# Encoder trunk in split single precision: ScalarE, VectorE and TensorE queues of the gated stages written in another order

## The chip, the cores and the metric

The kernel runs on one core of one Trainium2 chip. The metric is device time in microseconds of one execution. Times are given as the median of three executions of the kernel before; the profile is of one execution.

## The reference, cut to what matters

Two sequences of 256 tokens (512 columns in all) go through a trunk of two layers with model width 1024. Layer 0 mixes with a Mamba-2 SSD scan and latent attention, layer 1 with gated linear attention (GLA). After each mixer comes a convolutional FFN, which is where most of the change lies:

```python
def dwconv_centred(x, w, b):      # depthwise, 3 taps along the sequence, plus bias
    ...
def conv_ffn(h, w_in, conv_w, conv_b, w_out):
    u = dwconv_centred(jnp.einsum('bsd,df->bsf', h, w_in), conv_w, conv_b)
    gate, up = jnp.split(u, 2, axis=-1)
    return jnp.einsum('bsf,fd->bsd', jax.nn.gelu(gate, approximate=True) * up, w_out)

def trunk(x, p):
    for layer in range(DEPTH):
        h = rmsnorm(x, ...)
        m = ssd_mla_mixer(h, ...) if layer % 2 == 0 else gla_mixer(h, ...)
        x = x + rmsnorm(m, ...)
        h = rmsnorm(x, ...)
        x = x + rmsnorm(conv_ffn(h, ...), ...)
```

The FFN's inner width is 2816 for the gate and for the up half, that is 22 chunks of 128 features each. The SSD mixer's step sizes are `dt = softplus(dt_raw + dt_bias)`, and their product with `-exp(a_log)` is summed along the sequence.

## The kernel before, in words

**Layout.** Features lie on the partitions, the 512 tokens of both sequences on the free axis. Every large product takes weights in blocks of 128 output features: block `f` is up to 8 tiles of 128x128, one for each 128 input features. All blocks of the program stand in one list (`STREAM`, `BLOCKS`): `hin` 24 blocks, `mla` 8, `hout` 16, `fin0` 44, `fout0` 24, `gin` 25, `gout` 8, `fin1` 44, `fout1` 24.

**Split precision.** Single precision is made of two parts. ScalarE copies a block to `whi` (`hi`, L284), GpSimd subtracts to get `wlo` (`lo`, L290), and TensorE runs three matmuls for each tile (`three`, L307): hi by hi, hi by lo, lo by hi. A full block is 24 matmuls of 512 columns. Activations are split in the same way (`xw_hi` and `xw_lo`, `g_hi` and `g_lo`).

**Order.** Each engine's queue is written out by hand; each `wait_ge` stops everything behind it on its engine. Weight slots are reused: there are 4, and 6 in the stretches of `WIDE`, which cover both FFNs and the start of `gin`. SyncE loads block `f` when the block that held its slot before is finished. The dictionary `SPLIT_AT` says at which place of the stream a block is split: `his(act, at)` on ScalarE and `los(pool, at)` on GpSimd split the block whose slot was freed by block `at - 1`. With 6 slots that is block `at + 5`; with 4 slots it is block `at + 3`.

**Norms.** The products of `hin`, `fin` and `gin` run on inputs that are not yet normed. Their sums of squares go through TensorE (`pe_res_sums`, L429), a square root on ScalarE, a reciprocal and a diagonal on VectorE, a spreading matmul (`pe_res_spread`, L436) and a copy to `rstd` (L495). Only then can VectorE scale a finished bank to SBUF (`scaled`, L638, traced at L639), which also frees the bank. Both matmul steps are placed between the matmuls of some block through `product(..., beside=...)`, where the key is the number of tiles done.

**The FFN's first product** (`pe_fin`, `act_fin`, `dve_fin`, `pool_fin`). The two blocks `2t` (gate) and `2t + 1` (up) make a pair, 22 pairs. TensorE writes block `j` to one of six banks and from `j = 6` on waits until block `j - 6` is scaled (`fin_u`). For each block VectorE scales the bank to `ubuf[u]`, ScalarE makes the centre tap and bias in `cbuf[u]` (L664), and VectorE adds the left and right taps with two scalar_tensor_tensor instructions (`dve_taps`, L630 and L634). Then ScalarE does the gelu (L671), VectorE multiplies gate by up (L701), ScalarE copies to `g_hi` (L675), and VectorE subtracts to `g_lo` (L683). In the kernel before VectorE scales both blocks of a pair, subtracts `g_lo` of the pair before, and then does the four taps and the product. ScalarE makes both centres, then splits one weight block, does the gelu, splits the second, and copies `g_hi`.

**After it** `fout` multiplies by the 22 chunks of `g` in three blocks of 8, 7 and 7 chunks for each 128 outputs; the third block of the first output waits for `g_lo` of chunk 21.

**The start of `hin`.** Three blocks run in a group while the input arrives. Blocks from 2 on use three banks in turn, so block 5 waits until block 2 is scaled. Block 0 holds the raw step sizes: `act_dt` and `dve_dt` turn them into `dt` and its sums.

**The start of `gin`.** Block 0 holds the gates' low-rank input. After block 4 TensorE starts a small product into bank 4 for gate 0, whose minimum with zero VectorE takes at L1600; block 5 needs the bank of block 2, and waits until that is scaled.

## Time and profile before

| what | value |
|---|---|
| median of 3 executions | 1460.74 us (1458.38 to 1463.31) |
| the profiled execution, whole time | 1463.31 us |
| its span from first to last instruction | 1461.5 us |
| TensorE busy | 1395.4 us, 95% of the span |
| VectorE, ScalarE, GpSimd busy | 829.6, 645.0, 637.8 us |
| TensorE clock granted, mean | 0.976 of full speed |

TensorE's matmuls overlap, so the distance from the start of one to the start of the next counts, not the duration of one. In the rows PE is TensorE, DVE is VectorE, ACT is ScalarE and POOL is GpSimd. A row of the timeline gives the start, the time taken, the engine, the line, the output and the inputs, how many instructions were merged (x2), and in brackets how long the engine had been idle and who released it.

### The profile page before, as it was taken

The numbers are of one execution on the slowest core, as the hardware profiler recorded it, in microseconds if no ns is written. First come the engines' busy times: TensorE is split into PE (matmuls) and PEld (weight loads), VectorE is DVE, ScalarE is ACT, GpSimd is POOL, SyncE is SP. The second block draws the span as 40 slices with busy tenths as digits, with TensorE's granted clock in tenths as the row PEclk, the third lists the DMA queues.
The fourth block names the chain that finished last, engine by engine and source line by source line (L and its number), as shares of the span: only waits on it lengthen the run. The fifth ranks groups of instructions, "written<-read, shape, count | busy, mean of one in ns | idle before, by whom it ended". The sixth has DMA issues, their size and how long they took to land.

```text
span 1461.5 us, 16755 instructions
## 1 busy us (share of the span) xinstructions
PE 1395.4 (95%) x6722; PEld 1149.7 (79%) x6722; DVE 829.6 (57%) x1011; ACT 645.0 (44%) x983; POOL 637.8 (44%) x291
## 2 busy tenths in 40 slices
PE   6999798898999999999999999998999999999997
PEld 6778565677889888888888977887798888888886
DVE  5656488564007999888100755345247998885003
ACT  4543465555234544344223465534445444443221
POOL 2345486103551464544555244421723554545550
PEclk9999899999999999999999999988999999999999
DMA  5222100112322333323332312211113233233331
GB/s 189 81 87 87 36 1 1 37 29 79 94 87 87 101 90 98 101 87 93 94 97 92 113 58 87 87 44 44 58 59 116 87 100 100 88 98 94 92 92 58
DMA packets 36686, 117.77 MB, mean 81 GB/s; under 512 B 3840, under 2 KB 8320, under 8 KB 36608
## 3 DMA queue, kind: packets, MB, share of 16 engines
q1 hardware_dynamic: 35888, 114.63, 25.4%
q10 hardware_dynamic: 720, 2.06, 0.4%
q8 instruction: 53, 0.87, 0.2%
q14 instruction: 25, 0.20, 0.0%
HBM read 114.58 MB, written 2.10 MB: 80 GB/s over the span
## 4 chain that ended last, share of the span: by engine, by line
PE 77%; DVE 7%; ACT 3%; issue 1%; POOL 0%; DVEq 0%; ACTq 0%
PE bank L311 23%; PE bank L313 22%; PE bank L312 22%; PE bank L1149 2%; PE bank L1282 1%; PE bank L1283 1%; PE bank L1758 1%; DVE ebuf L1015 1%; DVE ebuf L1022 1%; PE bank L1305 1%; DVE xres L558 1%; PE bank L401 1%; ACT prob L1354 1%; PE bank L1740 0%; DVE m_ffn L551 0%
## 5 line engine op out<-in xcount | busy, mean ns | idle before, releaser
L294 POOL TENSOR_TENSOR wlo<-raw,whi 128x1024 fp32r<-128x1024 f32 (+2 forms) x216 | 528.7, 2461 | 708.2 <-ACT whi L288 708.2
L311 PE MATMUL bank<-xw_hi,whi 128*128 128x512 f32 (+1 forms) x1360 | 516.8, 380 | 16.2 <-DVE xw_lo L577 12.9
L313 PE MATMUL bank<-xw_hi,wlo 128*128 128x512 f32 (+1 forms) x1360 | 506.4, 372 | 0.0
L312 PE MATMUL bank<-xw_lo,whi 128*128 128x512 f32 (+1 forms) x1360 | 506.0, 372 | 0.0
L288 ACT ACTIVATE whi<-raw 128x1024 fp32r<-128x1024 f32 (+2 forms) x217 | 220.7, 1023 | 224.3 <-DMA raw<-in_fout 113.7
L311 PEld LDWEIGHTS bank<-xw_hi,whi 128*128 128x128 f32 x1360 | 259.8, 191 | 67.7 <-issue 17.3
L312 PEld LDWEIGHTS bank<-xw_lo,whi 128*128 128x128 f32 x1360 | 259.7, 191 | 47.5 <-issue 3.6
L313 PEld LDWEIGHTS bank<-xw_hi,wlo 128*128 128x128 f32 x1360 | 259.5, 191 | 45.5
L530 DVE RECIPROCAL small<-small 128x2 f32<-128x2 f32 (+1 forms) x12 | 2.0, 170 | 351.6 <-ACT small L467 337.5
L634 DVE SCALAR_TENSOR_TENSOR cbuf<-ubuf,par,cbuf 128x510 f32<-128x510 f32 x100 | 170.8, 1708 | 3.5
L630 DVE SCALAR_TENSOR_TENSOR cbuf<-ubuf,par,cbuf 128x510 f32<-128x510 f32 x100 | 152.2, 1522 | 0.6 <-ACT cbuf L664 0.6
L639 DVE TENSOR_TENSOR ubuf<-bank,rstd 128x512 f32<-128x512 f32 x116 | 78.0, 686 | 125.4 <-PE bank L313 117.7
L311 PE MATMUL bank<-g_hi,whi 128*128 128x512 f32 (+1 forms) x396 | 146.0, 369 | 0.1
L313 PE MATMUL bank<-g_hi,wlo 128*128 128x512 f32 (+1 forms) x396 | 145.3, 367 | 0.0
L312 PE MATMUL bank<-g_lo,whi 128*128 128x512 f32 (+1 forms) x396 | 145.3, 367 | 0.0
L675 ACT ACTIVATE g_hi<-cbuf 128x512 fp32r<-128x512 f32 x44 | 27.8, 633 | 201.4 <-DVE cbuf L701 201.4
L311 PEld LDWEIGHTS bank<-g_hi,whi 128*128 128x128 f32 x396 | 74.7, 189 | 13.5 <-DVE g_lo L683 0.8
L312 PEld LDWEIGHTS bank<-g_lo,whi 128*128 128x128 f32 x396 | 74.6, 188 | 12.8
L313 PEld LDWEIGHTS bank<-g_hi,wlo 128*128 128x128 f32 x396 | 74.5, 188 | 12.7
L664 ACT ACTIVATE cbuf<-ubuf,par 128x512 f32<-128x512 f32 x88 | 69.8, 813 | 31.2 <-DVE ubuf L639 31.1
L1149 PE MATMUL bank<-ebuf,xdt 128*64 128x256 f32 (+1 forms) x256 | 46.0, 339 | 4.4 <-DVE ebuf L1022 3.3
L1149 PEld LDWEIGHTS bank<-ebuf,xdt 128*64 128x64 f32 x256 | 31.8, 141 | 21.5 <-DVE ebuf L1022 7.8
(252 smaller groups left out, 1485.6 us busy)
## 6 DMA issues: line engine op xcount, KB each, us to landing
raw<-in_fin SPq DMA_DIRECT2D x88, 512.0 KB, 3.6
raw<-in_fout SPq DMA_DIRECT2D x32, 448.0 KB, 3.3
raw<-in_gin SPq DMA_DIRECT2D x25, 512.0 KB, 3.6
raw<-in_hin SPq DMA_DIRECT2D x24, 512.0 KB, 3.6
raw<-in_hout SPq DMA_DIRECT2D x16, 512.0 KB, 3.6
raw<-in_fout SPq DMA_DIRECT2D x16, 512.0 KB, 3.5
raw<-in_gout SPq DMA_DIRECT2D x8, 512.0 KB, 3.8
xres<-in_x SPq DMA_DIRECT2D x8, 256.0 KB, 8.5
```

Of the source, the lines that this page charges most:

```text
L288: nc.scalar.activation(whi[s][:, 0:n], raw[s][:, 0:n], ACT.Copy).then_inc(w_hi, 1)
L294: engine.tensor_tensor(wlo[s][:, 0:n], raw[s][:, 0:n], whi[s][:, 0:n].bitcast(F32), ALU.subtract).then_inc(w_lo, 1)
L311: first = nc.tensor.matmul(out_ap, wh, ah, start=start, stop=False)
L312: nc.tensor.matmul(out_ap, wh, al, start=False, stop=False)
L313: return first, nc.tensor.matmul(out_ap, wl, ah, start=False, stop=stop)
L401: last = nc.tensor.matmul(bank[7][:, b:b + 1], part[:, b * P:(b + 1) * P], ones[:, 0:1], start=i == 0, stop=i == len(parts) - 1)
L630: nc.vector.scalar_tensor_tensor(out=req(dst[:])[:, :, 1:SEQ], in0=req(src[:])[:, :, 0:SEQ - 1], scalar=prm(w, of), in1=req(dst[:])[:, :, ...
L634: nc.vector.scalar_tensor_tensor(out=req(dst[:])[:, :, 0:SEQ - 1], in0=req(src[:])[:, :, 1:SEQ], scalar=prm(w, of + 2 * n), in1=req(dst[:] ...
L639: return nc.vector.tensor_tensor(out_ap, src[:], rstd[:], ALU.mult)
L664: nc.scalar.activation(cbuf[u][:], ubuf[u][:], ACT.Identity, bias=prm(f"fb{l}", u * FF + t), scale=prm(f"fw{l}", 2 * FF + u * FF + t)).the ...
L675: nc.scalar.activation(ck(g_hi, t), cbuf[3][:], ACT.Copy).then_inc(sem("fin_hi"), 1)
L1149: last = nc.tensor.matmul(bank[4 + c % 2][u * HDIM:(u + 1) * HDIM, r * SEQ + l0:r * SEQ + l0 + b - a], xdt[:, x_at:x_at + HDIM], ebuf[n % ...
```

## The change

It writes five things in another order. No matmul, tile size or transfer is added or taken away.

1. `act_res_rstd` no longer splits a weight block between the square root and the copy to `rstd`. That block is split by `act_fin` ahead of the centre of block 1, by `act_hin` ahead of the square root, and by `act_gin` ahead of gate 0.
2. The sums and the spread of the norm stand later between TensorE's matmuls.
3. In the FFN and in `hin`'s convolution ScalarE and VectorE finish one block's taps before they touch the other's; ScalarE splits a weight block ahead of each centre. VectorE subtracts `g_lo` in the pair itself, after `g_hi`.
4. `dve_dt` stands ahead of the scaling of blocks 2 and 3, and the exponential of `a_log` after the logarithm.
5. In `gin`, for gates 0 to 2, VectorE takes the minimum between the scalings of the two blocks of a turn.

```diff
@@ -486,11 +486,10 @@
...
-        def act_res_rstd(act, k, at):
+        def act_res_rstd(act, k):
             act.wait_ge(sem("res_ss"), of("res_ss", k) + 1)
...
                                  scale=1.0 / D).then_inc(sem("res_sd"), 1)
-            his(act, at)
             act.wait_ge(sem("res_sp"), of("res_sp", k) + 1)
@@ -502,7 +501,7 @@
...
                 his(act, at)
-            act_res_rstd(act, k, end + 1)
+            act_res_rstd(act, k)
@@ -652,55 +651,54 @@
...
                 product(pe, base + j, fbank(j)[:], xw_hi, xw_lo,
-                        beside={2: lambda: pe_res_sums(pe, k), 7: lambda: pe_res_spread(pe, k)} if j == g else None)
+                        beside={4: lambda: pe_res_sums(pe, k)} if j == g else
+                        {2: lambda: pe_res_spread(pe, k)} if j == g + 1 else None)
...
                 for u in range(2):
-                    act.wait_ge(sem("fin_u"), of("fin_u", l) + 2 * t + u + 1)
-                    if t:
+                    j = 2 * t + u
+                    if j:
+                        his(act, base + j)
+                    act.wait_ge(sem("fin_u"), of("fin_u", l) + j + 1)
+                    if u == 0 and t:
                         act.wait_ge(sem("fin_prod"), of("fin_prod", l) + t)
+
                     nc.scalar.activation(cbuf[u][:], ubuf[u][:], ACT.Identity, bias=prm(f"fb{l}", u * FF + t),
                                          scale=prm(f"fw{l}", 2 * FF + u * FF + t)).then_inc(sem("fin_mid"), 1)
-                if t:
-                    his(act, base + 2 * t)
-                act.wait_ge(sem("fin_taps"), of("fin_taps", l) + 4 * t + 2)
-                if t:
-                    act.wait_ge(sem("fin_prod"), of("fin_prod", l) + t)
-                nc.scalar.activation(cbuf[2][:], cbuf[0][:], ACT.Gelu_apprx_tanh).then_inc(sem("fin_gelu"), 1)
-                if t:
-                    his(act, base + 2 * t + 1)
+                    if u == 0:
+                        act.wait_ge(sem("fin_taps"), of("fin_taps", l) + 4 * t + 2)
+                        if t:
+                            act.wait_ge(sem("fin_prod"), of("fin_prod", l) + t)
+                        nc.scalar.activation(cbuf[2][:], cbuf[0][:], ACT.Gelu_apprx_tanh).then_inc(
+                            sem("fin_gelu"), 1)
                 act.wait_ge(sem("fin_prod"), of("fin_prod", l) + t + 1)
...
-            def low(t):
-
+            def body(t, ft):
+                for u in range(2):
+                    j = 2 * t + u
+                    dve.wait_ge(mm, base + j + 1)
+                    if ft >= 1:
+                        dve.wait_ge(sem("fin_taps"), of("fin_taps", l) + 2 * j - 2)
+                    scaled(dve, ubuf[u][:], fbank(j)).then_inc(sem("fin_u"), 1)
+                    dve_taps(dve, ubuf[u], cbuf[u], f"fw{l}", 2 * FF, u * FF + t, "fin_mid", "fin_taps",
+                             2 * FF * l + j)
+                dve.wait_ge(sem("fin_taps"), of("fin_taps", l) + 4 * t + 4)
+                dve.wait_ge(sem("fin_gelu"), of("fin_gelu", l) + t + 1)
+                if ft >= 1:
+                    dve.wait_ge(sem("fin_lo"), of("fin_lo", l) + t)
+                nc.vector.tensor_tensor(cbuf[3][:], cbuf[2][:], cbuf[1][:], ALU.mult).then_inc(
+                    sem("fin_prod"), 1)
                 dve.wait_ge(sem("fin_hi"), of("fin_hi", l) + t + 1)
...
                     sem("fin_lo"), 1)
-            for t in range(FF):
-                for u in range(2):
-                    j = 2 * t + u
-                    dve.wait_ge(mm, base + j + 1)
-                    if t:
-                        dve.wait_ge(sem("fin_taps"), of("fin_taps", l) + 2 * j - 2)
-                    scaled(dve, ubuf[u][:], fbank(j)).then_inc(sem("fin_u"), 1)
-                if t:
-                    low(t - 1)
-                for u in range(2):
-                    dve_taps(dve, ubuf[u], cbuf[u], f"fw{l}", 2 * FF, u * FF + t, "fin_mid", "fin_taps",
-                             2 * FF * l + 2 * t + u)
-                dve.wait_ge(sem("fin_taps"), of("fin_taps", l) + 4 * t + 4)
-                dve.wait_ge(sem("fin_gelu"), of("fin_gelu", l) + t + 1)
-                if t:
-                    dve.wait_ge(sem("fin_lo"), of("fin_lo", l) + t)
-                nc.vector.tensor_tensor(cbuf[3][:], cbuf[2][:], cbuf[1][:], ALU.mult).then_inc(
-                    sem("fin_prod"), 1)
-            low(FF - 1)
+            body(0, 0)
+            turns(dve, 1, FF, body)
@@ -730,7 +728,8 @@
...
                 product(pe, base + j, hbank(j)[:], xw_hi, xw_lo,
-                        beside={1: lambda: pe_res_sums(pe, -1), 6: lambda: pe_res_spread(pe, -1)} if j == 3 else None)
+                        beside={6: lambda: pe_res_sums(pe, -1)} if j == 3 else
+                        {2: lambda: pe_res_spread(pe, -1)} if j == 4 else None)
             for j in range(3, 2 * SIDE):
@@ -753,15 +752,13 @@
...
                 for u in range(2):
-                    c = 2 * t + u - 4
+                    c, fc = 2 * t + u - 4, 2 * ft + u - 4
+                    his(act, base + 2 * t + u)
                     act.wait_ge(sem("hin_u"), 2 * t + u + 1)
-                    if c >= 2:
+                    if fc >= 2:
                         act.wait_ge(sem("hin_silu"), c - 1)
...
                                          scale=prm("cw", 12 + c)).then_inc(sem("hin_mid"), 1)
-                for u in range(2):
-                    c = 2 * t + u - 4
-                    his(act, base + 2 * t + u)
                     act.wait_ge(sem("hin_taps"), 2 * c + 2)
@@ -771,7 +768,8 @@
...
             his(act, base)
-            act_res_rstd(act, -1, base + 1)
+            his(act, base + 1)
+            act_res_rstd(act, -1)
             act_dt(act)
@@ -792,18 +790,15 @@
...
                 if j == 1:
-                    dve_dt_first(dve)
-            dve_dt(dve)
+                    dve_dt(dve)
...
                 for u in range(2):
-                    c = 2 * t + u - 4
+                    c, fc = 2 * t + u - 4, 2 * ft + u - 4
                     dve.wait_ge(mm, base + 2 * t + u + 1)
-                    if c >= 2:
+                    if fc >= 2:
                         dve.wait_ge(sem("hin_taps"), 2 * c - 2)
                     scaled(dve, ubuf[u][:], hbank(2 * t + u)).then_inc(sem("hin_u"), 1)
-                for u in range(2):
-                    c = 2 * t + u - 4
                     dve_taps(dve, ubuf[u], cbuf[u], "cw", 12, c, "hin_mid", "hin_taps", c)
@@ -841,15 +836,10 @@
...
             nc.scalar.activation(cbuf[2][0:64, :], cbuf[2][0:64, :], ACT.Exp, scale=-1.0).then_inc(sem("dt_act"), 1)
-            nc.scalar.activation(small[0:64, 0:1], prm("alog")[0:64], ACT.Exp).then_inc(sem("dt_act"), 1)
-            act.wait_ge(sem("dt_act"), 3)
+            act.wait_ge(sem("dt_act"), 2)
             nc.scalar.activation(cbuf[3][0:64, :], cbuf[2][0:64, :], ACT.Ln,
                                  bias=ones[0:64, 0:1]).then_inc(sem("dt_act"), 1)
-
-        def dve_dt_first(dve):
-            dve.wait_ge(sem("hin_u"), 1)
-            nc.vector.tensor_scalar(dt_f, mq[0:64, 0:T], prm("dtb")[0:64], 0.0, ALU.add, ALU.max).then_inc(
-                sem("dt_dve"), 1)
+            nc.scalar.activation(small[0:64, 0:1], prm("alog")[0:64], ACT.Exp).then_inc(sem("dt_act"), 1)
@@ -857,9 +847,12 @@
...
                 dve.wait_ge(sem("dt_dve"), k)
-            dve.wait_ge(sem("dt_act"), 4)
+            dve.wait_ge(sem("hin_u"), 1)
+            step(nc.vector.tensor_scalar(dt_f, mq[0:64, 0:T], prm("dtb")[0:64], 0.0, ALU.add, ALU.max))
+            dve.wait_ge(sem("dt_act"), 3)
             done(1)
             step(nc.vector.tensor_tensor(dt_f, dt_f, cbuf[3][0:64, :], ALU.add))
+            dve.wait_ge(sem("dt_act"), 4)
             done(2)
@@ -1475,7 +1468,8 @@
...
                 product(pe, base + j, gbank(j)[:], xw_hi, xw_lo,
-                        beside={4: lambda: pe_res_sums(pe, 1), 8: lambda: pe_res_spread(pe, 1)} if j == 3 else None)
+                        beside={6: lambda: pe_res_sums(pe, 1)} if j == 3 else
+                        {2: lambda: pe_res_spread(pe, 1)} if j == 4 else None)
@@ -1516,8 +1510,7 @@
...
-                if t:
-                    his(act, base + 2 * t + 1)
+                his(act, base + 2 * t + 1)
                 act.wait_ge(sem("gate_mm"), t + 1)
@@ -1593,7 +1586,7 @@
...
                         scaled(dve, ck(gqkv, 2 * t + u), gbank(1 + 2 * t + u)).then_inc(sem("gin_u"), 1)
-                        if u == (t < 3):
+                        if u == 0:
                             if ft:
```

## Rows read from the trace of the kernel before

**Rows 1.** The page: busy time, share of the span and instructions of an engine.

```profile
PE 1395.4 (95%) x6722; PEld 1149.7 (79%) x6722; DVE 829.6 (57%) x1011; ACT 645.0 (44%) x983; POOL 637.8 (44%) x291
```

**Rows 2.** Stretches: length, busy time (instructions) of the five engines, TensorE clock, DMA.

```profile
467.34:689.39 222.05, 222.05 (x973) 181.47 (x972) 196.73 (x171) 101.12 (x129) 108.67 (x41) 1.00 0.33 101
...
1105.24:1327.28 222.04, 221.95 (x972) 181.49 (x971) 197.01 (x171) 100.96 (x129) 107.55 (x41) 1.00 0.33 101
...
51.00:55.00 4.00, 4.00 (x12) 3.09 (x12) 3.90 (x4) 0.00 (x0) 1.64 (x1) 0.57 0.01 4
...
354.00:358.00 4.00, 2.45 (x10) 1.88 (x11) 1.22 (x2) 1.54 (x2) 0.24 (x1) 1.00 0.21 39
```

**Rows 3.** Timeline of TensorE in the FFNs and in hin.

```profile
468.73 0.28 PE L432 MATMUL bank<-ones,sqacc 128*128 128x1 f32 x2
...
473.08 0.59 PE L438 MATMUL bank<-ubuf,ones 128*128 128x512 f32 x1
...
699.83 0.50 PE L311 MATMUL bank<-g_hi,whi 128*128 128x512 f32 x1
...
39.26 0.59 PE L438 MATMUL bank<-ubuf,ones 128*128 128x512 f32 x1
...
50.07 0.47 PE L311 MATMUL bank<-xw_hi,whi 128*128 128x512 f32 x1 [2.94 <-POOL wlo L294]
```

**Rows 4.** Timeline of ScalarE at the start of fin0.

```profile
469.71 0.26 ACT L491 ACTIVATE small<-bank,par 128x4 f32<-128x4 f32 x1 [6.51 <-PE bank L432]
...
474.14 0.60 ACT L495 ACTIVATE rstd<-bank 128x512 f32<-128x512 f32 x1 [2.98 <-PE bank L438]
475.50 1.52 ACT L664 ACTIVATE cbuf<-ubuf,par 128x512 f32<-128x512 f32 x2 [0.76 <-DVE ubuf L639]
...
478.33 0.63 ACT L671 ACTIVATE cbuf<-cbuf 128x512 f32<-128x512 f32 x1
480.09 0.64 ACT L675 ACTIVATE g_hi<-cbuf 128x512 fp32r<-128x512 f32 x1 [1.12 <-DVE cbuf L701]
...
482.12 1.04 ACT L288 ACTIVATE whi<-raw 128x1024 fp32r<-128x1024 f32 x1
```

**Rows 5.** Timeline of VectorE at the start and the end of fin0.

```profile
474.77 1.29 DVE L639 TENSOR_TENSOR ubuf<-bank,rstd 128x512 f32<-128x512 f32 x2 [3.85 <-ACT rstd L495]
476.35 0.75 DVE L630 SCALAR_TENSOR_TENSOR cbuf<-ubuf,par,cbuf 128x510 f32<-128x510 f32 x1 [0.29 <-ACT cbuf L664]
...
479.36 0.69 DVE L701 TENSOR_TENSOR cbuf<-cbuf 128x512 f32<-128x512 f32 x1
...
483.22 2.98 DVE L630 SCALAR_TENSOR_TENSOR cbuf<-ubuf,par,cbuf 128x510 f32<-128x510 f32 x1
...
699.08 0.69 DVE L683 TENSOR_TENSOR g_lo<-cbuf,g_hi 128x512 fp32r<-128x512 f32 x1 [0.69 <-ACT g_hi L675]
```

**Rows 6.** Timeline of GpSimd in fin0.

```profile
483.24 2.41 POOL L294 TENSOR_TENSOR wlo<-raw,whi 128x1024 fp32r<-128x1024 f32 x1 [9.62 <-ACT whi L288]
```

**Rows 7.** Timeline of ScalarE in hin.

```profile
44.45 1.28 ACT L846 ACT_TABLE_LOAD   x1
45.75 0.72 ACT L846 ACTIVATE cbuf<-cbuf,ones 64x512 f32<-64x512 f32 x1
```

**Rows 8.** Timeline of VectorE in hin.

```profile
40.95 1.29 DVE L639 TENSOR_TENSOR mq<-bank,rstd 128x512 f32<-128x512 f32 x2 [3.83 <-ACT rstd L495]
...
47.74 2.73 DVE L868 TENSOR_TENSOR_SCAN ebuf<-ones,ebuf 32x256 f32<-32x256 f32 x1
...
55.10 0.68 DVE L876 TENSOR_TENSOR at_lo<-ebuf,at_hi 64x512 fp32r<-64x512 f32 x1
```

**Rows 9.** Timeline of TensorE, ScalarE and VectorE in gin.

```profile
847.29 0.59 PE L1486 MATMUL bank<-lrk,wsel 128*128 128x512 f32 x1
...
848.35 0.69 ACT L1524 ACTIVATE cbuf<-bank,par 128x512 f32<-128x512 f32 x1 [5.86 <-PE bank L1486]
...
849.07 0.75 DVE L1600 TENSOR_SCALAR ubuf<-bank,par 128x512 f32<-128x512 f32 x1 [4.53 <-ACT cbuf L1524]
```

## The prediction

> **What bounds the kernel now.** Read the busy shares first: TensorE is busy 95% of the span [rows 1]. It is therefore the bound as a whole, and the 66 us that it is not busy are too few to hold much of a gain. Then the stretches: from the fifth block of fin0 to its last, 40 blocks take 222.05 us, with TensorE busy throughout at the full clock [rows 2]. Less some 1.4 us for the norm's sums and spread, that is 5.51 us a block, 0.69 us a tile and 11.03 us a pair. VectorE is busy 196.73 us of the same 222.05 [rows 2], 89%. The reader is to see in this row that VectorE runs close behind TensorE in the FFNs. Its margin is 1.3 us a pair, so it matters how its work is interleaved with that of the others. Last come the timelines of single engines, read side by side, because this change moves waits and not work.
>
> One thing must be seen there. A tap of VectorE takes 0.75 us [rows 5], but the one that starts at 483.22 takes 2.98 us, and GpSimd's subtraction for a weight block runs from 483.24 to 485.65 [rows 6]. The tap ends at 486.20, 0.55 us after it. While GpSimd holds that subtraction, a tap waits for all of it. The other thing is the clock. After TensorE idled 2.94 us ahead of 50.07 [rows 3], the stretch from 51 to 55 was granted 0.57, in good part the lower level of 1.2 GHz, which costs 0.43 of 4 us, 1.7 us. The stretch 354 to 358, with idle pieces of up to some 1.5 us, stays at 1.00 [rows 2].
>
> **The change in the FFN loop.** Count VectorE's round for one pair, from the start of a product L701 (M) to the next. Hand-overs from ScalarE to VectorE or back take 0.03 to 0.05 us in these rows: L701 ends at 480.05 and `g_hi` starts at 480.09 [rows 4, 5]. Back to back, instructions overlap by some 0.09 us.
>
> - `g_hi` starts at M + 0.73 and takes 0.64 [rows 4]. `g_lo` waits for it now: start M + 1.39, 0.69 [rows 5]. In the kernel before, this wait of 0.7 us was filled with the next pair's scalings.
> - ScalarE goes on with the split of a weight block, M + 1.33 to M + 2.38 (1.04, [rows 4]); GpSimd subtracts from M + 2.46 to M + 4.87 (2.41, [rows 6]).
> - VectorE scales the gate block: M + 1.99 to M + 2.68 (two take 1.29, [rows 5]). The centre is made from M + 2.72 to M + 3.54 (two take 1.52, so 0.82 for one, [rows 4]).
> - The first tap wants to start at M + 3.58, finds GpSimd at work until M + 4.87, and ends 0.55 after that, at M + 5.42. The second ends at M + 6.21.
> - ScalarE does the gelu from M + 6.24 (0.63, [rows 4]), then the second split, M + 6.78 to M + 7.83, and only then the up block's centre, M + 7.74 to M + 8.56. VectorE scales the up block in between and waits.
> - GpSimd's second subtraction runs from M + 7.91 to M + 10.32. The third tap ends at M + 10.87, the fourth at M + 11.66, and the next product starts at M + 11.69.
>
> The round is 11.69 us against TensorE's 11.03. It contains two collisions of about 2 us each, as the pair before did, but now also some 4 us in which VectorE waits for ScalarE. So VectorE's round becomes the bound in both FFNs. TensorE can't run away from it either: the weights of block 2t + 5 are ready at M + 4.87 of turn t and those of block 2t + 6 at M + 10.32, so TensorE idles about 0.7 us a pair, and at the end it waits for `g_lo` of chunk 21. A split now stands ahead of each centre and could hold it up if its transfer had not landed. With TensorE several blocks ahead the slot's last user has long been done, so SyncE's load, which waits for that block, is early; I cost this wait at nothing, and if it came it would show as ScalarE waiting for a transfer.
>
> The start: the spread moves from tile 7 of block 4 to tile 2 of block 5, 3 tiles or 2.07 us later, from 473.08 [rows 3] to 475.15. The sums move by two tiles, to 470.1. The square root follows 0.98 us after them (468.73 and 469.71, [rows 3, 4]), and 4 us are left for the reciprocal and the diagonal, so they don't set it. The copy to `rstd` starts 1.06 after the spread [rows 3, 4] and the first scaling 0.63 after that [rows 4, 5]: 476.84. Centre, two taps and gelu lead to 480.53, where the split of block 6 begins; its low part is ready at 484.07. The first product starts at 485.44. TensorE is at block 6 at 479.8 (467.34 + 2 x 5.51 + 1.4) and waits 4.3 us.
>
> The end: the last product starts 21 rounds later, less some 1.0 us because three of the last splits are blocks of 7 tiles and so are shorter on GpSimd: 485.44 + 245.5 - 1.0 = 729.9. `g_lo` is done at 732.0. TensorE starts the third block of fout0 at 699.83 now, directly behind `g_lo` (699.08 to 699.77, [rows 3, 5]). Afterwards it starts there at 732.0, 32.2 us later, after an idle of about 12 us, and I add 1.7 us for the clock. That is 33.9 us. The FFN of layer 1 has the same rows (its 40 blocks take 222.04 us, [rows 2]), so twice: **67.8 us**. The round can be 11.3 if the hand-overs are all at their shortest and the taps run on a little faster behind GpSimd, and 12.2 if each costs 0.05 more; 21 rounds and two FFNs make that -16.4 and +21.4 us.
>
> **hin.** The spread moves from tile 6 of block 3 to tile 2 of block 4: 4 tiles, 2.75 us, from 39.26 [rows 3]. Scaling (40.95, [rows 8]) and the chain on ScalarE shift with it. The logarithm (45.75, [rows 7]) starts at 48.3: 2.75 later, 0.2 earlier for the exponential that has left its place. This exponential of `a_log` now needs a table of its own behind the logarithm. A load and the step to its function take 1.30 us (44.45 to 45.75, [rows 7]), the exponential 0.2, so VectorE's product with it starts at 50.55. From there the scans and the two copies take what they take now, 0.5 and 47.74 to 55.78, of which GpSimd blocks two scans [rows 8]; the two splits again fall on them. That gives 59.1. Only now block 2 is scaled, 59.75, and TensorE may start block 5, at 59.8 against 50.07: **9.7 us**. The slow clock after it is there before as well [rows 2]; after a longer idle it may cost up to 1.7 more. Removing this cover is the point: in the kernel before blocks 2 and 3 were scaled ahead of the chain, and only the weights were 2.94 us late.
>
> The Trainium skill, "ScalarE: Activation LUTs", What ACT_TABLE_LOAD costs, gives a drain of 1380 ns beside the load of 1283 ns. By it the switch would cost 2.66 us, hin 11.1 and the sum 83.3. This case's rows have 1.30 us from the load's start to its function.
>
> **gin.** VectorE now takes gate 0's minimum ahead of scaling block 2. That minimum waits for the gate product behind block 4 (847.29) and ScalarE's absolute value (848.35), and lies at 849.07 to 849.82 [rows 9]. The next selection of weights and the scaling follow, to 850.6. Block 5 needs that bank and starts some 2.7 us late. The idle is near that of hin, so I add the clock's 1.7, with 0 as the other end: **4.4 us**. The turns after it have a bank in hand. The spread is 2 tiles later and the weight split stands behind it; both are covered by the 5.9 us that ScalarE idled ahead of the gate [rows 9].
>
> The convolution of hin gets the same interleaving, but without product, gelu and `g_lo`. Its round is the one above less 1.39 and 0.69 us and the product's step of 0.7, some 9 us, under TensorE's 11. It costs nothing, and if that cover is gone 6 pairs are too few for more than 3 us.
>
> **Sum.** 67.8 + 9.7 + 4.4 = 81.9 us on the profiled execution's 1463.3 is 1545.2. That execution is 2.6 above the median, so 1542.6 against 1460.7; I say 1543.
>
> **Rivals.**
>
> *A, the forecast:* VectorE's round of 11.3 to 12.2 binds both FFNs. 1526 to 1566, with 1517 where the round only just equals TensorE's.
>
> *B, the loops stay with TensorE.* If a collision is missed, because a weight block lands late and GpSimd's subtraction no longer meets a tap, the round is 9.9 us. Then an FFN costs only its start, 4.3 + 1.7 us: 12.0 + 9.7 + 4.4 = 26.1, that is 1487. For it: the collisions make up 4 us of the round. Against: weights are ready early when TensorE is ahead, and ScalarE's order itself puts the subtraction 1.1 us ahead of the tap. It decides at a round of 11.03.
>
> *C, the clock falls in the loop.* TensorE would idle 0.7 us in each round. If each idle were followed by the 1.7 us seen in [rows 2], TensorE would need 12.7 us a pair, there would be no idle left, and the clock would stay up: so every second one at most holds, a mean of 12.2. That is 21 x 2 x 0.5 = 21 us more, 1564; all of them would be 1585. Against it: idle pieces of up to 1.5 us left the clock at 1.00 [rows 2].
> The Trainium skill, "TensorE: Matmul & The Clock Gate", A second HAM failure mode, says that short idles between groups of matmuls as banks are cycled make the clock swing. By that rule C's figure would hold.
>
> *D, the other side: not slower.* hin's idle of 2.94 us ahead of block 5 and the 1.7 us of slow clock behind it would go if scaling and weights were ready by 47.1, and nothing else bound: 1456. Against: both are behind the logarithm, which now ends at 49.0.
>
> **Chances.** A 0.76, B 0.10, between B and A (a round of 10.3 to 11.0) 0.05, C 0.06, D 0.02, another cause 0.01. The predicted time is A's. A's and the lower half of C's lie in 1515 to 1570, which leaves some 2 in 10 out. Faster by over 0.3% 0.02, within 0.3% (some 4 us, what a measurement of this kernel can tell from no change) 0.02, slower 0.96.
>
> **What the changed profile would show.** The products L701 stand 11.7 us apart in both FFNs, all through, with one long tap of each block; VectorE waits for the centres L664. TensorE's blocks in fin have an idle of about 0.7 us a pair, and there is one of some 12 us ahead of the third block of the first output of fout, at about 742 with hin's shift. Block 5 of hin starts at about 60, block 5 of gin some 3 us behind its gate product. Products 11.0 apart with TensorE's spans at 222 us would be B; a granted clock under 0.95 within fin would be C. The forecast fails most if the taps don't meet GpSimd, and by 4 us for each 0.1 us in the round.

## The result, and the profile after

The kernel after takes 1535.59 us (median of 4, 1533.26 to 1538.52) against 1460.38 before (median of 4, 1458.38 to 1463.31). The ratio is 1.0514, interval 1.0488 to 1.0541: 75.2 us slower. The forecast was 1543 with a range of 1515 to 1570. The profiled executions differ by 72.4 us in span, 1533.9 against 1461.5, and the accounts below are made against that.

The page of after, busy shares, the chain that ended last, and the two groups of taps:

```profile
PE 1413.5 (92%) x6722; PEld 1154.9 (75%) x6722; DVE 768.4 (50%) x1011; ACT 644.5 (42%) x984; POOL 613.7 (40%) x291
...
PE 44%; DVE 26%; ACT 14%; issue 4%; POOL 1%; DVEq 0%; ACTq 0%; POOLq 0%
...
L629 DVE SCALAR_TENSOR_TENSOR cbuf<-ubuf,par,cbuf 128x510 f32<-128x510 f32 x100 | 189.1, 1891 | 128.1 <-ACT cbuf L668 115.6
L633 DVE SCALAR_TENSOR_TENSOR cbuf<-ubuf,par,cbuf 128x510 f32<-128x510 f32 x100 | 75.0, 750 | 3.5
```

Against [rows 1] VectorE is busy for 61 us less, and the kernel is slower. Nearly all of the 61 us lies in the taps, which took 323.0 us before and take 264.1 now, so GpSimd holds them up less than it did. The two groups on the page of before:

```profile
L634 DVE SCALAR_TENSOR_TENSOR cbuf<-ubuf,par,cbuf 128x510 f32<-128x510 f32 x100 | 170.8, 1708 | 3.5
L630 DVE SCALAR_TENSOR_TENSOR cbuf<-ubuf,par,cbuf 128x510 f32<-128x510 f32 x100 | 152.2, 1522 | 0.6 <-ACT cbuf L664 0.6
```

The chain explains it: 26% of the span now runs through VectorE and 14% through ScalarE, where the page of before had 7% and 3%. The last two rows of the page of after name the place. Of each pair of taps the first (L629) takes 1891 ns on average and the second (L633) 750 ns, and ahead of the first VectorE waited 115.6 us for the centre.

Stretches of after: length, busy time (instructions) of the five engines, clock, DMA. They answer to [rows 2]; the first and third are the same 40 blocks of fin0 and fin1.

```profile
474.88:715.37 240.49, 228.25 (x972) 180.74 (x971) 163.13 (x164) 95.73 (x124) 93.84 (x40) 0.99 0.31 95
495.00:700.00 205.00, 200.41 (x858) 159.34 (x857) 143.82 (x141) 82.89 (x107) 86.25 (x36) 1.00 0.29 90
1145.49:1385.97 240.48, 228.68 (x973) 181.80 (x971) 162.99 (x163) 95.74 (x124) 93.85 (x40) 0.99 0.31 95
888.00:893.00 5.00, 4.82 (x21) 3.91 (x22) 2.47 (x4) 4.46 (x5) 1.38 (x1) 1.00 0.00 0
```

The 40 blocks take 240.5 us instead of 222.05, in both layers alike. TensorE is busy for 228 of them: neither it nor VectorE (163) is full. What is full is a loop that runs through VectorE, ScalarE and GpSimd, and TensorE is not on it.

One round of that loop, first on VectorE:

```profile
492.85 0.69 DVE L695 TENSOR_TENSOR cbuf<-cbuf 128x512 f32<-128x512 f32 x1
494.24 0.69 DVE L698 TENSOR_TENSOR g_lo<-cbuf,g_hi 128x512 fp32r<-128x512 f32 x1 [0.69 <-ACT g_hi L677]
494.85 0.68 DVE L638 TENSOR_TENSOR ubuf<-bank,rstd 128x512 f32<-128x512 f32 x1
496.42 1.75 DVE L629 SCALAR_TENSOR_TENSOR cbuf<-ubuf,par,cbuf 128x510 f32<-128x510 f32 x1 [0.89 <-ACT cbuf L668]
498.21 0.75 DVE L633 SCALAR_TENSOR_TENSOR cbuf<-ubuf,par,cbuf 128x510 f32<-128x510 f32 x1
498.87 0.68 DVE L638 TENSOR_TENSOR ubuf<-bank,rstd 128x512 f32<-128x512 f32 x1
501.31 2.28 DVE L629 SCALAR_TENSOR_TENSOR cbuf<-ubuf,par,cbuf 128x510 f32<-128x510 f32 x1 [1.76 <-ACT cbuf L668]
503.63 0.75 DVE L633 SCALAR_TENSOR_TENSOR cbuf<-ubuf,par,cbuf 128x510 f32<-128x510 f32 x1
504.41 0.69 DVE L695 TENSOR_TENSOR cbuf<-cbuf 128x512 f32<-128x512 f32 x1
```

then on ScalarE:

```profile
493.58 0.63 ACT L677 ACTIVATE g_hi<-cbuf 128x512 fp32r<-128x512 f32 x1 [3.81 <-DVE cbuf L695]
494.11 1.04 ACT L288 ACTIVATE whi<-raw 128x1024 fp32r<-128x1024 f32 x1
495.56 0.82 ACT L668 ACTIVATE cbuf<-ubuf,par 128x512 f32<-128x512 f32 x1 [0.41 <-DVE ubuf L638]
498.99 0.63 ACT L674 ACTIVATE cbuf<-cbuf 128x512 f32<-128x512 f32 x1 [2.61 <-DVE cbuf L633]
499.53 1.04 ACT L288 ACTIVATE whi<-raw 128x1024 fp32r<-128x1024 f32 x1
500.48 0.80 ACT L668 ACTIVATE cbuf<-ubuf,par 128x512 f32<-128x512 f32 x1
```

and on GpSimd:

```profile
495.23 2.40 POOL L294 TENSOR_TENSOR wlo<-raw,whi 128x1024 fp32r<-128x1024 f32 x1 [3.75 <-ACT whi L288]
500.65 2.40 POOL L294 TENSOR_TENSOR wlo<-raw,whi 128x1024 fp32r<-128x1024 f32 x1 [3.02 <-ACT whi L288]
```

From product to product it is 492.85 to 504.41, 11.56 us. Read the three together. GpSimd subtracts 495.23 to 497.63, the tap that started at 496.42 ends at 498.17. GpSimd subtracts 500.65 to 503.05, the tap from 501.31 ends at 503.59. Both end 0.54 us after the subtraction, as in [rows 5, 6]. The split on ScalarE that feeds the subtraction stands directly ahead of the centre that the same tap waits for, so the two meet in every block. What VectorE waits for (0.69, 0.89 and 1.76 us in this round) had been filled in the kernel before with scalings of the other block and with the last pair's `g_lo`.

Who TensorE waited for in after, total us, times, longest:

```profile
PE bank L311 <- DVE g_lo L698: 19.8, 2, 10.8
PE bank L311 <- POOL wlo L294: 17.0, 30, 3.8
...
PE bank L311 <- DVE ubuf L638: 7.1, 2, 3.5
```

and where, in TensorE's timeline:

```profile
59.32 0.80 PE L311 MATMUL bank<-xw_hi,whi 128*128 128x512 f32 x1 [12.62 <-DVE mq L638]
...
491.63 0.56 PE L311 MATMUL bank<-xw_hi,whi 128*128 128x512 f32 x1 [3.83 <-POOL wlo L294]
...
715.37 0.50 PE L311 MATMUL bank<-g_hi,whi 128*128 128x512 f32 x1 [3.54 <-DVE ubuf L638]
...
736.62 0.80 PE L311 MATMUL bank<-g_hi,whi 128*128 128x512 f32 x1 [10.76 <-DVE g_lo L698]
...
888.18 0.50 PE L311 MATMUL bank<-xw_hi,whi 128*128 128x512 f32 x1 [2.29 <-DVE gqkv L638]
```

These rows are hin's block 5, fin0's block 6, the first and the third block of fout0, and gin's block 5. Between fin0's block 6 and the end of fin0 stand 16 short idle pieces of 0.25 to 0.40 us, the first at 532 us. From them and from the starts of the blocks, the 72.4 us of the span divide so: 7.5 up to the fourth block of fin0 (467.34 before, 474.88 after); 31.3 for the rest of fin0 with fout0; 1.4 from there to fin1; 32.2 for fin1 with fout1.

### The profile page after: what moved, and what is told of

The parts are those of the page before. It is cut to its first block, busy times and chain, and to the rows that moved or that the text cites. A ratio compares the mean times of both kernels' runs of the same rounds, so it can differ in the third digit from the quotient of the medians.

```text
span 1533.9 us, 16715 instructions
## 1 busy us (share of the span) xinstructions
PE 1413.5 (92%) x6722; PEld 1154.9 (75%) x6722; DVE 768.4 (50%) x1011; ACT 644.5 (42%) x984; POOL 613.7 (40%) x291
## 4 chain that ended last, share of the span: by engine, by line
PE 44%; DVE 26%; ACT 14%; issue 4%; POOL 1%; DVEq 0%; ACTq 0%; POOLq 0%
PE bank L311 12%; PE bank L312 12%; PE bank L313 12%; DVE cbuf L629 11%; ACT cbuf L668 4%; DVE cbuf L633 4%; ACT whi L288 3%; DVE ubuf L638 2%; DVE cbuf L695 2%; ACT g_hi L677 2%; ACT cbuf L674 2%; PE bank L1142 2%; PE bank L1275 1%; PE bank L1276 1%; DVE ebuf L1008 1%
## 5 line engine op out<-in xcount | busy, mean ns | idle before, releaser
L294 POOL TENSOR_TENSOR wlo<-raw,whi 128x1024 fp32r<-128x1024 f32 (+2 forms) x216 | 504.0, 2337 | 808.7 <-ACT whi L288 808.7
L629 DVE SCALAR_TENSOR_TENSOR cbuf<-ubuf,par,cbuf 128x510 f32<-128x510 f32 x100 | 189.1, 1891 | 128.1 <-ACT cbuf L668 115.6
L311 PE MATMUL bank<-g_hi,whi 128*128 128x512 f32 (+1 forms) x396 | 149.1, 377 | 26.9 <-DVE g_lo L698 19.8
L633 DVE SCALAR_TENSOR_TENSOR cbuf<-ubuf,par,cbuf 128x510 f32<-128x510 f32 x100 | 75.0, 750 | 3.5
L674 ACT ACTIVATE cbuf<-cbuf 128x512 f32<-128x512 f32 x44 | 27.8, 632 | 109.4 <-DVE cbuf L633 109.4
```

Source lines behind the costliest of these rows:

```text
L294: engine.tensor_tensor(wlo[s][:, 0:n], raw[s][:, 0:n], whi[s][:, 0:n].bitcast(F32), ALU.subtract).then_inc(w_lo, 1)
L311: first = nc.tensor.matmul(out_ap, wh, ah, start=start, stop=False)
L629: nc.vector.scalar_tensor_tensor(out=req(dst[:])[:, :, 1:SEQ], in0=req(src[:])[:, :, 0:SEQ - 1], scalar=prm(w, of), in1=req(dst[:])[:, :, ...
L633: nc.vector.scalar_tensor_tensor(out=req(dst[:])[:, :, 0:SEQ - 1], in0=req(src[:])[:, :, 1:SEQ], scalar=prm(w, of + 2 * n), in1=req(dst[:] ...
L674: nc.scalar.activation(cbuf[2][:], cbuf[0][:], ACT.Gelu_apprx_tanh).then_inc(sem("fin_gelu"), 1)
```

## The experiments

Theory: the loop's order puts VectorE's round above TensorE's, because a tap of each block meets GpSimd and because VectorE now waits where it had other work. Rivals: one part alone carries the cost (the late `g_lo`, or the collisions, or the place of the split), or the moved norm does, or the loss is at the starts of stages and not in the loop. All times are medians; the kernel before ran beside each, at 1460.3 to 1460.8.

**The loop alone.** Before, with `act_fin` and `dve_fin` of after; the first split stays in `act_res_rstd`.

```diff
-                    if j:
+                    if j > 1:
                         his(act, base + j)
```

> The kernel before with only the loops of ScalarE and VectorE in fin0 and fin1 taken from the change; hin, gin and the places of the norm's sums and spread stay as before. Theory (the FFN loops are most of the loss; the round binds from the first product on): rounds of 11.6 us, the first product 4.4 us earlier in each FFN than in the changed kernel, so 26 to 28 us for each FFN and 1511 to 1517 us. Rival (the late start and hin's stall carry the loss together with the loops): under 1500 us.

1517.89 us, ratio 1.0386 (1.0364 to 1.0408), 57.1 us slower. From fin0's fourth block to the third of fout0 it takes 257.5 us (466.51 to 723.98) against 232.5 before and 261.7 after. So the loop is worth +25.0 and the later norm +4.3 on top of it. The loop holds three quarters of the whole loss; the time is 0.9 us above the top of the range that was expected.

**All but the loop.** After, with `act_fin` and `dve_fin` of before; the split that had stood in `act_res_rstd` comes ahead of the loop.

```diff
+            his(act, base + 1)
             for t in range(FF):
```

> The changed kernel with the FFN loops of before; hin, gin and the later sums and spreads stay as changed. The first weight split of each FFN stands ahead of its first centre. Theory: TensorE binds the FFNs, and what is left is hin's stall of 9.7 us, of which some 2 to 3 us are given back later, and gin's 2.8: 1467 to 1473 us. Rival (the later sums and spreads cost in each FFN as well): 4 to 8 us more, 1475 us or above.

1483.72 us, ratio 1.0160 (1.0144 to 1.0176), 22.9 us slower. That is more than either the theory or its rival gave. The rival names the cause: the later norm costs something in each FFN even where the loop doesn't bind. TensorE's longest wait in fin0 up to 510 us:

```profile
PE bank L311 <- POOL wlo L294: 3.2, 1, 3.2
```

It is the start of block 7. `rstd` is late, so the centres are, and the splits behind them; fin0 takes 225.6 and fin1 226.9 us from the fourth block to the last, against 222.05. The parts add up to 57.1 + 22.9 = 80, and together they cost 75.2. The difference of 4.8 us is no larger than the three intervals leave open (about 3, 2 and 4 us either way), so no overlap of the two parts is shown. In particular the later norm is not hidden behind the loop: up to the third block of fout0 it costs 4.3 us with the loop and 4.1 without it (the kernel with the later norm alone, below, takes 236.6 us where before takes 232.5).

**`g_lo` one pair later.** After, with the subtraction behind the next pair's first scaling, as far as possible where it was before.

```diff
                     scaled(dve, ubuf[u][:], fbank(j)).then_inc(sem("fin_u"), 1)
+                    if u == 0 and ft >= 1:
+                        low(t - 1)
                     dve_taps(dve, ubuf[u], cbuf[u], f"fw{l}", 2 * FF, u * FF + t, "fin_mid", "fin_taps",
```

> The changed kernel, but VectorE subtracts g_lo of a pair only after it has scaled the next pair's gate block, so the wait of 0.7 us for g_hi is filled. Theory (the first half of the round is set by ScalarE's copy, then its weight split, then GpSimd's subtraction, which the first tap has to wait for): nothing is gained, rounds of 11.6 us as in the changed kernel, 1533 to 1537 us. Rival (the round is the sum of VectorE's own waits, so each one that is filled comes off): rounds of 10.9 to 11.0 us, which is TensorE's own pace, 40 to 60 us less than the changed kernel, 1475 to 1500 us. A round 0.4 shorter, because the centre no longer waits for the late scaling, would be 1518 us.

1535.92 us, ratio 1.0515 (1.0498 to 1.0533): the same as after. VectorE's timeline, from product to product:

```profile
505.65 0.69 DVE L702 TENSOR_TENSOR cbuf<-cbuf 128x512 f32<-128x512 f32 x1
...
507.04 0.69 DVE L684 TENSOR_TENSOR g_lo<-cbuf,g_hi 128x512 fp32r<-128x512 f32 x1
508.70 2.29 DVE L629 SCALAR_TENSOR_TENSOR cbuf<-ubuf,par,cbuf 128x510 f32<-128x510 f32 x1 [0.96 <-ACT cbuf L668]
...
517.23 0.69 DVE L702 TENSOR_TENSOR cbuf<-cbuf 128x512 f32<-128x512 f32 x1
```

The wait of 0.69 us for `g_hi` is gone, the tap starts 0.5 us earlier after its product, and takes that much longer: 2.29 instead of 1.75. The round is 11.58. So this wait of 30.7 us in total (44 times 0.7) costs nothing. In the first half of a round the path goes product, `g_hi`, split, GpSimd, tap; VectorE's own queue isn't on it.

**No subtraction on GpSimd in fin.** The low part of fin0's and fin1's weights is set to zero and not computed, in after and in before; both kernels so leave the product with that part out of their results. That leaves the work of every other engine as it is and takes the collisions away.

```diff
             eng.wait_ge(w_hi, f + 1)
+            if BLOCKS[f][0] in ("fin0", "fin1"):
+                engine.memset(wlo[s][:, 0:n].bitcast(F32), 0.0).then_inc(w_lo, 1)
+                return
```

> The changed kernel, but in fin0 and fin1 GpSimd writes zeros to the low parts of the weights in place of the subtraction, so the low part's product is left out of the result; all matmuls are still run. Theory (VectorE's round needs its two collisions with GpSimd to be longer than TensorE's 11.03 us): the taps take 0.75 us, VectorE's round would be 9.0 us, TensorE binds the FFNs again and each costs only its late start, 1475 to 1487 us. Rival (the waits between ScalarE and VectorE alone are enough): rounds stay above 11.03 us and the time above 1510 us.

> The kernel before with the same zeros in place of GpSimd's subtraction in fin0 and fin1 (the low part's product is left out of the result). It has the same collisions, two a pair. Theory (VectorE's round of 9.0 to 9.6 us lies under TensorE's there, so collisions cost nothing): no change, 1456 to 1463 us. Rival (the shorter GpSimd work gives time in itself, through earlier weights or a faster tail): over 8 us less, 1452 or lower.

After becomes 1479.83 us, ratio to before 1.0129 (1.0114 to 1.0144): 55.8 of the 75.2 us are gone. Before becomes 1459.27, ratio 0.9989 (0.9977 to 1.0000), no change that can be told. VectorE in after's variant:

```profile
508.93 0.75 DVE L632 SCALAR_TENSOR_TENSOR cbuf<-ubuf,par,cbuf 128x510 f32<-128x510 f32 x1 [1.75 <-ACT cbuf L671]
510.50 0.69 DVE L698 TENSOR_TENSOR cbuf<-cbuf 128x512 f32<-128x512 f32 x1
...
519.53 0.69 DVE L698 TENSOR_TENSOR cbuf<-cbuf 128x512 f32<-128x512 f32 x1
```

At the start of the stage, where banks are waiting, its round is 9.03 us, below TensorE's 11.03, and the 40 blocks take 224.5 us. In before's variant VectorE's round at the same place is 5.41 us:

```profile
478.23 0.69 DVE L704 TENSOR_TENSOR cbuf<-cbuf 128x512 f32<-128x512 f32 x1
...
483.64 0.69 DVE L704 TENSOR_TENSOR cbuf<-cbuf 128x512 f32<-128x512 f32 x1
```

So the new order adds 3.6 us to the round, nearly all of it waiting, and the two collisions add 2.5 (9.03 to 11.56). The kernel before has collisions without the waits: VectorE is busy for 9.8 us of each pair with them [rows 2] and stays below 11.03. The collisions alone cost nothing, and the new order alone costs nothing in the loop: it takes both to pass TensorE's pace. The 19.1 us that are left are those of hin, gin and the later norm.

**The split behind the centre.** After, with one line moved.

```diff
-                    if j:
-                        his(act, base + j)
                     act.wait_ge(sem("fin_u"), of("fin_u", l) + j + 1)
...
                                          scale=prm(f"fw{l}", 2 * FF + u * FF + t)).then_inc(sem("fin_mid"), 1)
+                    if j:
+                        his(act, base + j)
```

> The changed kernel, but ScalarE splits each weight block directly behind the centre instead of ahead of it. Theory by the same count of the round: the first two taps are done before GpSimd starts, the gelu and the second centre come 0.9 us earlier, and the second half meets both subtractions one after the other; the round is 11.0 to 11.1 us, as long as TensorE's pair, each FFN gains about 11 us and the time is 1508 to 1518 us. Rival (collisions are an average share of the work wherever the split stands): rounds of 11.6 us and 1533 to 1537 us.

1500.74 us, ratio 1.0277 (1.026 to 1.0295), 34.9 us faster than after. Both the time and the round had been expected higher. VectorE's timeline:

```profile
504.62 0.69 DVE L695 TENSOR_TENSOR cbuf<-cbuf 128x512 f32<-128x512 f32 x1
...
511.21 1.33 DVE L629 SCALAR_TENSOR_TENSOR cbuf<-ubuf,par,cbuf 128x510 f32<-128x510 f32 x1 [0.89 <-ACT cbuf L666]
512.58 2.77 DVE L633 SCALAR_TENSOR_TENSOR cbuf<-ubuf,par,cbuf 128x510 f32<-128x510 f32 x1
515.38 0.69 DVE L695 TENSOR_TENSOR cbuf<-cbuf 128x512 f32<-128x512 f32 x1
```

The round is 10.76, just under TensorE's. The gain is not in the collisions: the four taps take 2.60 us more than four times 0.75 here and 2.53 in after. It is in the wait for the centre, which no longer stands behind a split: the first tap of each block starts 0.89 us after VectorE's last work, where in after the second block's waited 1.76. By its list of waits TensorE still waits 10.3 us for `g_lo` in two pieces, one at the end of each FFN, and 5.0 us for weights at the start of each. So the place of one line on ScalarE carries nearly half of the loss.

**hin: the chain for the step sizes behind the scalings.** After, with `dve_dt` behind the scaling of blocks 2 and 3, as before; only its first step stays at `j == 1`.

```diff
                 if j == 1:
-                    dve_dt(dve)
+                    dve_dt_first(dve)
+            dve_dt(dve)
```

> The changed kernel with VectorE's step-size chain back behind the scaling of blocks 2 and 3 of hin, but with ScalarE's exponential of a_log still behind the logarithm. Theory: block 5 no longer waits for its bank but still for its weights, whose split stands behind that exponential; it starts at 53.6 instead of 59.3 us, and the time is 1528 to 1532 us. Rival 1 (the table switch on ScalarE and not VectorE's order holds block 5): no change, 1534 to 1537 us. Rival 2 (all of it comes back, block 5 at 50): 1524 to 1527 us.

1529.14 us, ratio 1.0470 (1.0455 to 1.0485), 6.5 us less than after. Block 5 starts 19.9 us after block 3 (34.96 to 54.90) and not 25.5; it had been expected at 53.6. What it waits for now is its weights:

```profile
PE bank L311 <- POOL wlo L294: 7.0, 1, 7.0
```

Taking the wait for the bank away leaves the next one, for a split that stands behind ScalarE's logarithm and exponential. The kernel before has this wait too, with 2.94 us [rows 3].

**hin: that wait alone, in the kernel before.** Two kernels. The first moves the split of block 5; the second moves this one and, in the convolution, the first split of each pair.

```diff
-            act_dt(act)
             his(act, base + 2)
+            act_dt(act)
             his(act, base + 3)
```

> The kernel before with ScalarE's split of hin's block 5 ahead of the step-size chain instead of behind it. Theory: TensorE's idle of 2.9 us ahead of block 5 goes, and with it the stretch of slow clock behind it (1.7 us): 1455 to 1458 us, the fastest version so far. Rival (the step-size chain, 1 us later, or VectorE's scaling of block 4 behind it takes the place of the wait): 1459 to 1462 us.

1459.14 us (median of 12), ratio 0.9988 (0.9976 to 1.0000): the rival's figure. The wait moves from block 5 to block 7, whose split stands behind both centres of the first pair:

```profile
PE bank L311 <- POOL wlo L294: 1.9, 1, 1.9
```

The second adds this to it, in hin's convolution:

```diff
             def conv(t, ft):
+                his(act, base + 2 * t)
                 for u in range(2):
...
                     c = 2 * t + u - 4
-                    his(act, base + 2 * t + u)
+                    if u:
+                        his(act, base + 2 * t + u)
```

> The kernel before with the split of hin's block 5 ahead of the step-size chain and, in hin's convolution, the first split of a pair ahead of its centres (where the change has it too). Theory from the run before this (TensorE's wait moved from block 5 to block 7, 1.9 us, because that block's split stood behind both centres): neither wait is left, 1453 to 1458 us, faster than both kernels. Rival (the wait moves on again, to a later block or to VectorE's taps): 1458 to 1461 us.

1457.09 us (median of 12, 1453.49 to 1459.29), ratio 0.9973 (0.9963 to 0.9983). Between 40 and 70 us TensorE waits 0.2 us for weights. It is the fastest kernel of this study, 3.2 us below the kernel before.

**The norm later in the FFNs alone, and gin's minimum alone**, each in the kernel before.

```diff
-                        beside={2: lambda: pe_res_sums(pe, k), 7: lambda: pe_res_spread(pe, k)} if j == g else None)
+                        beside={4: lambda: pe_res_sums(pe, k)} if j == g else
+                        {2: lambda: pe_res_spread(pe, k)} if j == g + 1 else None)
```

> The kernel before with only the norm's sums and spread of fin0 and fin1 at their later places (tile 4 of block 4, tile 2 of block 5). Theory from the run with the FFN loops of before (a new wait of 3.2 us ahead of block 7 in each FFN): block 7's weight split stands behind the centres, which follow rstd, 2.07 us later; block 7 waits 2.0 to 2.5 us for its weights in each FFN, with up to 1.7 us of slow clock behind it: 1464 to 1469 us. Rival (the later norm is caught up under TensorE's work, as the prediction had it for all but block 6): no change, 1458 to 1463 us.

1467.55 us, ratio 1.0056 (1.0042 to 1.0070), 7.3 us for two FFNs: an idle of 2.5 us ahead of block 7 and a slow clock behind it.

```profile
484.68 0.47 PE L311 MATMUL bank<-xw_hi,whi 128*128 128x512 f32 x1 [2.49 <-POOL wlo L294]
```

```diff
-                        if u == (t < 3):
+                        if u == 0:
```

> The kernel before with only gin's edit: gates 0 to 2 take their minimum between the two scalings. Theory: block 5 of gin starts 2.3 to 2.8 us late for its bank, later blocks do not wait: 1463 to 1465 us if the clock falls in part of the executions behind that idle. Rival 1 (the clock is lower behind it in each execution): 1465 to 1467 us. Rival 2 (the later turns give it back): 1459 to 1461 us.

1464.54 us, ratio 1.0029 (1.0018 to 1.0040), 4.3 us. The stretch behind gin's block 5:

```profile
849.00:853.00 4.00, 4.00 (x12) 3.13 (x13) 1.78 (x2) 3.97 (x5) 0.82 (x1) 0.60 0.00 0
```

A clock of 0.60 over 4 us costs 1.6 us; with the 2.3 us of idle that makes 3.9.

## Why the prediction was right or wrong

The mechanism of rival A held, and its sum in the main; the forecast lies 7.4 us above the median, 9.5 us above by the span. Its steps:

- **The round.** Forecast 11.69 us, measured 11.56. The order of events, the two collisions and the tap's end 0.55 us behind the subtraction came as forecast; the first delayed tap ends at M + 5.32 against M + 5.42. The 21 rounds took 241.6 us (492.85 to 734.49) where 244.5 stood in the forecast. This is the term that was mis-sized, by 2.9 us, and it is all that the FFN's late `g_lo` was off by: +29.3 (232.5 to 261.7) against 32.2.
- **The reason given for the round** was partly wrong. The forecast charged VectorE 1.39 us for the late `g_lo`; `g_lo` one pair later changed nothing. In that half the bound goes over ScalarE and GpSimd, and the forecast's own figures had it so: the tap "wants to start at M + 3.58, finds GpSimd at work until M + 4.87".
- **TensorE in the loop.** Forecast about 0.7 us of idle in each round. There is none up to 532 us, and then 0.25 to 0.40 us a round.
- **The start.** The first product was forecast at 485.44; less the 7.54 us that all stands later it came at 485.31. TensorE waited 3.83 us for block 6, forecast 4.3.
- **The end.** The idle ahead of the third block of fout0 is 10.76 us, forecast some 12, and the clock behind it cost about what was added. The 3.54 us ahead of fout0's first block, a wait for a bank, were not in the forecast; the third block waits for `g_lo` in any case, so they do not come on top. Per FFN 31.3 and 32.2 against 33.9; two of them 63.5 against 67.8.
- **hin.** Block 5 comes 25.54 us after block 3 and not 15.84: +9.70, forecast 9.7. Only 7.5 us of it are left at fin0 in the two profiled executions. Before, TensorE has a stretch at a low clock at 157 to 160 us (7 matmuls at the 1.2 GHz level, some 1.6 us) that after lacks; most of the 2.2 us lies there. This is a difference between executions and not the change: the kernel with the later norm alone has before's order up to fin0 and lacks the stretch too. The five traces with before's order up to there (before, the loop alone, before without the subtraction, the later norm alone, gin's minimum alone) reach fin0's fourth block at 463.7 to 467.3 us, mean 466.1; five with after's order (after, all but the loop, `g_lo` later, after without the subtraction, the split behind the centre) reach it at 474.9 to 476.2, mean 475.8. The means are 9.7 us apart, as forecast.
- **hin's table switch.** Forecast 1.30 us from the load's start to the function, not 2.66. After has it so:

```profile
47.95 0.72 ACT L840 ACTIVATE cbuf<-cbuf,ones 64x512 f32<-64x512 f32 x1
48.69 1.28 ACT L842 ACT_TABLE_LOAD   x1
49.98 0.20 ACT L842 ACTIVATE small<-par 64x1 f32<-64x1 f32 x1
```

The load starts 0.02 us after the logarithm has ended, and the exponential 1.29 us later. By the drain named in the Trainium skill, "ScalarE: Activation LUTs", What ACT_TABLE_LOAD costs, there would be another 1.38 us; the trace doesn't have them.
- **gin.** In proportion this is the term that was mis-sized most. Block 5 is 2.8 us later relative to block 3 (16.27 against 13.49), forecast 2.7. The 1.7 us for the clock were not paid: 888 to 893 has 1.00. All of gin and GLA added 1.4 us, where 4.4 stood in the sum. The rest of the gap is again one of executions: before has a stretch of low clock at the start of gin, some 1.5 us, that after lacks at its place (854 to 858, clock 1.00).

```profile
816.00:820.00 4.00, 4.00 (x21) 3.95 (x21) 2.08 (x5) 2.70 (x7) 0.00 (x0) 0.58 0.65 235
```

- **hin's convolution** cost nothing, as said.
- **Rival B** was decided by the runs without the subtraction: if no tap meets GpSimd, the loss is 19.1 us, forecast 26.1. The forecast let the collisions make up 4 us of the round; they make up 2.5. Its condition, weights that arrive late, didn't come up: no split in fin0 waited for a transfer.
- **Rival C** didn't occur: over 205 us with 15 idle pieces of 0.25 to 0.40 us the clock was 1.00. The rule that stands behind it, of the Trainium skill, "TensorE: Matmul & The Clock Gate", A second HAM failure mode, isn't borne out by this loop.
- **Rival D** named a gain that is there in hin, 2.94 us and 1.7 for the clock behind it, though the change is not what gets it. Splits at an earlier place do, and they gain 3.2 us, not 4.6.

What stays open is what sets these low-clock stretches, which differ from one execution to the next: most of the account by stages rests on one profiled execution of each kernel, and the medians differ by 75.2 us where the spans differ by 72.4.

## What to carry to other kernels

For an order written by hand, write down one round across all engines with measured durations and compare it with the bound engine's, before looking at busy shares: here VectorE went from 89% to 68% busy in the stage and its round became the limit. What another engine waits for should not stand behind work that can be done later: moving the split behind the centre was worth 34.9 us of 75, although GpSimd held the taps as long as before. And a wait in the list is not yet a cost: 30.7 us of waits for `g_hi` cost nothing, while a wait taken away in hin only uncovered the next.

## What the runs showed of the hardware

The same 2.3 us of idle ahead of gin's block 5 stands in seven of the traces. It left the clock at 1.00 in four of them, after among these, and was followed by 0.57 to 0.60 over 4 us in three, among them the kernel with gin's minimum alone. In hin the idle's length did not set how many matmuls ran at the 1.2 GHz level behind it: 5 to 13 in five traces with 12.6 us of idle (12 in after), and 5 to 13 in five with 2.9 us (7 in before).

A tap that meets GpSimd's subtraction, which has two inputs in SBUF, ends 0.54 to 0.55 us after it, in all 94 long taps of after. GpSimd's memset does not hold a tap. Both engines in before without the subtraction:

```profile
503.82 0.95 POOL L295 MEMSET wlo<- 128x1024 f32 x1 [8.10 <-ACT whi L288]
...
503.93 0.74 DVE L633 SCALAR_TENSOR_TENSOR cbuf<-ubuf,par,cbuf 128x510 f32<-128x510 f32 x1
```

The tap lies wholly within the memset and takes its plain 0.74 us, and so do 32 others of that run. By the Trainium skill, "SBUF — State Buffer", 🔬 SBUF: two separate sides, a VectorE instruction with two SBUF inputs excludes only a GpSimd one that reads SBUF; the trace agrees.
